# Stage boundaries of a six-layer fp32 network: dilated input scaled early, last gate tiles in quarters, weight sums moved, projections begun early

## The edit

- `mix3`: ScalarE writes the gain-scaled, residue-ordered input H tile by tile as the residual gets complete; the root is no longer in H. It is multiplied into the two rotation tables (DC, DS) for queries and keys, and per token (`RC`, turned by small products) into the values when they leave PSUM. The square sum moves behind the first raw products, and GpSimd makes the first dilated weight sums before its last square addition.
- The last pair of gate tiles of each embedding layer goes through gate, multiplication and addition in four quarters (`last_gates`), each as soon as its products are there.
- In the norms with modulated gains ahead of a Strassen stage (`ffn0`, `ffn1`) the second weight sum and the input differences move behind the eight scaled tiles.
- `even_out` begins its first tile, and `dil_out` its first two, with the seven input tiles that are complete, before and between the last head's products; the first weights of `dil_out` are loaded earlier.
- ScalarE preloads one table set with both the logarithm and the exponential.

```diff
--- before.py
+++ after.py
@@ -253,7 +253,7 @@
     ple = ([cut(big, 1024 * i, 4, LAT // 2) for i in range(5)],) + mlp[1:]
-    m["PJ"] = cut(big, 5120, KD, LAT)
+    m["PJ"], m["RSP"] = cut(big, 5120, KD, LAT), cut(big, 23552, LAT)
     m["STR"] = {"up0": (up_sums, up_weights, up_parts),
@@ -310,9 +310,10 @@
 SUMS = KD - 2
+GATE_PIECES = KD + 2
 MM_COUNT = {n: KD + i for i, n in enumerate(NORMS)}
 ACC_COUNT = {n: SUMS * i for i, n in enumerate(NORMS)}
-LATE = ("mix2", "mlp2", "ple2", "mlp3", "ple3")
+LATE = ("mix2", "mlp2", "ple2", "mix3", "mlp3", "ple3")
 SC_ORDER = [c for k in range(KD) for c in (KD + k, 2 * KD + k, k)]
@@ -672,7 +673,14 @@
                 dil_head(h, False)
-            cols_phase("dil_out", a["attn_w_o_2"], 2, first_free=all_done("dil"))
+            def last_values_done(sl):
+                if sl == 0:
+                    sp.wait_ge(buf_full[1], BUFS["dil_out"] - 1)
+                else:
+                    for q in range(2):
+                        sp.wait_ge(buf_full[q], BUFS["dil_out"])
+            cols_phase("dil_out", a["attn_w_o_2"], 2, first_free=last_values_done)
             mlp_up_phase(1, "dil_out")
@@ -710,7 +718,19 @@
-            def cols_phase(name, iters, width, src=H, norm_of=None, conv=False):
+            def begun(name, n, k0, k1, width):
+                if k0 == 0:
+                    pe.wait_ge(ring_full[0], 32 * (FILLS[name] + 1))
+                    pe.wait_ge(buf_free[n], BUFS[name])
+                for k in range(k0, k1):
+                    for u, v in parts(width):
+                        last = mm(psl[:, n, u:v], WC[0][:, k, n * P:(n + 1) * P], O[:, k, u:v], start=(k == 0),
+                                  stop=(k == KD - 1))
+                if k1 == KD:
+                    last.then_inc(buf_full[n], 1)
+            def cols_phase(name, iters, width, src=H, norm_of=None, conv=False, ahead=0):
@@ -720,6 +740,9 @@
                             head = first and sl == n == 0
+                            if first and sl == 0 and n < ahead:
+                                begun(name, n, KD - 1, KD, width)
+                                continue
                             product(n, b + 2 * i + sl, [(WC[sl][:, k, n * P:(n + 1) * P], src[:, k, :])
@@ -1200,10 +1223,14 @@
             pe.wait_ge(s.r_u_out, 12 * H_EVEN)
+            pe.wait_ge(s.r_state, 12 * H_EVEN)
+            pe.wait_ge(s.r_o, 12 * H_EVEN)
+            pe.wait_ge(s.o_new, 2 * H_EVEN - 1)
+            begun("even_out", 0, 0, 2, T)
             delta_out_sums(H_EVEN - 1, whole(psc))
-
+            begun("even_out", 0, 2, KD - 1, T)
             pe.wait_ge(s.o_new, 2 * H_EVEN)
-            cols_phase("even_out", 2, T, O)
+            cols_phase("even_out", 2, T, O, ahead=1)
             square_sum("ffn0", T)
@@ -1352,13 +1379,12 @@
                 projection(1, psc[:, LAT:1024])
-                strassen(name, LAT, f"ple{2 + l}", between=later, own=KD * l)
+                strassen(name, LAT, f"ple{2 + l}", over=l == 1, between=later, own=KD * l)
...
-            square_sum("mix3", LAT)
             f, b = FILLS["dil"], BUFS["dil"]
@@ -1436,6 +1462,7 @@
                         raw_products()
+                        square_sum("mix3", LAT)
                     pe.wait_ge(s.u_free, 3 * e)
@@ -1447,6 +1474,11 @@
                         dil_turn(before, 2 * g + 1)
+                    if first:
+                        pe.wait_ge(s.l_rs, 1)
+                        for t in range(NRES):
+                            last = mm(psd[:, t:t + 1], m["RSP"][:, t * P:(t + 1) * P], ident[:, 0:1], start=True, stop=True)
+                        last.then_inc(s.l_rs, 1)
                     return e
@@ -1476,12 +1508,16 @@
                 dil_head(h, h - 1)
+            pe.wait_ge(s.l_o, 7)
+            begun("dil_out", 0, 0, KD - 1, LAT)
             for i in range(4):
                 dil_turn(7, i)
+                if i == 3:
+                    begun("dil_out", 1, 0, KD - 1, LAT)
                 dil_values(7, i)
             pe.wait_ge(s.l_o, 8)
-            cols_phase("dil_out", 2, LAT, O)
+            cols_phase("dil_out", 2, LAT, O, ahead=2)
             mlp(1)
@@ -1524,7 +1560,7 @@
             def logs():
-                act.preload_act_table(ACT.Ln)
+                act.preload_act_table_set("natural_log_exp_and_others")
@@ -1615,6 +1651,7 @@
             fn(m["e_beta"], m["gt"][:, :, 0:8], ACT.Sigmoid).then_inc(s.g_act, 1)
+            logs()
             chain(fn(m["e_la"], m["e_la"], ACT.Exp))
@@ -1963,6 +2000,15 @@
+                def gate(piece, t, x, y):
+                    act.wait_ge(s.ple_rs, GATE_PIECES * l + piece + 1)
+                    fn(m["GT"][:, t, x:y], m["GT"][:, t, x:y], ACT.Sigmoid).then_inc(s.ple_gate, 1)
+                def dil_input(k):
+                    act.wait_ge(s.x_ple, k + 1)
+                    fn(tiles(H[:, k, 0:LAT]), by_residue(X[:, k, 0:LAT]), ACT.Identity,
+                       scale=m["v_norm_mix_2"][:, KD + k:KD + k + 1]).then_inc(s.h_new, 1)
                 def gates(i, sl):
@@ -1971,9 +2017,17 @@
                             projected(c, psc[:, 0:LAT])
-                    for c in (2 * u, 2 * u + 1):
-                        act.wait_ge(s.ple_rs, KD * l + c + 1)
-                        fn(m["GT"][:, c % 2, :], m["GT"][:, c % 2, :], ACT.Sigmoid).then_inc(s.ple_gate, 1)
+                    if u == KD // 2 - 1:
+                        for p, (t, x, y) in enumerate(((0, LAT // 2, LAT), (1, 0, LAT // 2), (0, 0, LAT // 2),
+                                                       (1, LAT // 2, LAT))):
+                            if l == 0 and p == 2:
+                                act.wait_ge(s.u_m, made(STRASSEN[ple][1] + u, 2))
+                                for k in range(KD - 2):
+                                    dil_input(k)
+                            gate(2 * u + p, t, x, y)
+                    else:
+                        for c in (2 * u, 2 * u + 1):
+                            gate(c, c % 2, 0, LAT)
                     if l == 0 and u == 2:
@@ -1981,6 +2035,8 @@
                 for c in (KD - 2, KD - 1):
+                    if l == 0:
+                        dil_input(c)
                     square_of(after, LAT, c)
@@ -2020,10 +2076,14 @@
                     output(before)
-                act.wait_ge(buf_full[0], b + 2 * h + 1)
-                fn(m["DV"][:, 0, :], psl[:, 0, 0:LAT], ACT.Copy).then_inc(buf_free[0], 1)
-                act.wait_ge(buf_full[0], b + 2 * h + 2)
-                fn(m["DV"][:, 2, 0:256], psl[:, 0, 0:256], ACT.Copy).then_inc(buf_free[0], 1)
+                if before is None:
+                    act.wait_ge(s.l_rs, 3)
+                for g, n in ((0, 4), (2, 2)):
+                    act.wait_ge(buf_full[0], b + 2 * h + 1 + g // 2)
+                    for t in range(n):
+                        c = slice(t * P, (t + 1) * P)
+                        last = fn(m["DV"][:, g, c], psl[:, 0, c], ACT.Identity, scale=m["RC"][:, t:t + 1])
+                    last.then_inc(buf_free[0], 1)
                 for i in range(4):
@@ -2059,16 +2119,16 @@
                     weight_sums(strassen, 0, 0)
-                    weight_sums(strassen, 0, 1)
                 dve.wait_ge(s.n_rs, n + 1)
...
                     last.then_inc(s.n_scaled if name in MODS else s.h_new, 1)
-                    if strassen is not None and k in (2, 4, 6, 7):
-                        input_differences(strassen, name, width, (k - 1) // 2)
                 if strassen is not None:
+                    for j in range(KD // 2):
+                        input_differences(strassen, name, width, j)
                     input_sums(strassen, width)
+                    weight_sums(strassen, 0, 1)
@@ -2600,6 +2660,50 @@
+            def scaled_gate(i, x, y):
+                tt(m["GT"][:, i, x:y], m["GT"][:, i, x:y], RS[:, 0, x:y], mul).then_inc(s.ple_rs, 1)
+            def embed(l, c, x, y, piece):
+                dve.wait_ge(s.ple_gate, GATE_PIECES * l + piece + 1)
+                dve.wait_ge(s.ple_out, KD * l + c + 1)
+                chain(tt(TMP[:, c % 2, x:y], m["GT"][:, c % 2, x:y], m["PJ"][:, c, x:y], mul))
+                return tt(X[:, c, x:y], X[:, c, x:y], TMP[:, c % 2, x:y], add)
+            def last_gates(l, u):
+                _, base, ev, _ = STRASSEN[f"ple{l}"]
+                hw, n, o, c = LAT // 2, base + u, ev + u, 2 * u
+                c3, c4, d, e = m["STR"]["ple0"][2]
+                m1, m2, _, _, m5, m6, m7 = (v[:, 0:hw] for v in m["PROD"])
+                t1, t2 = (m["GT"][:, i, :] for i in range(2))
+                dve.wait_ge(s.u_copy, 2 * o + 1)
+                dve.wait_ge(s.u_m, made(n, 5))
+                chain(tt(t1[:, hw:LAT], m5, c3, add))
+                dve.wait_ge(s.u_copy, 2 * o + 2)
+                tt(d, c4, m5, sub).then_inc(s.u_free, 1)
+                scaled_gate(0, hw, LAT)
+                dve.wait_ge(s.u_m, made(n, 2))
+                chain(tt(t2[:, 0:hw], m2, c4, add))
```

(67 more changed lines are left out.)

## The program it belongs to

```python
def rmsnorm(x, g):
    xf = x.astype(jnp.float32)
    y = xf * lax.rsqrt(jnp.mean(xf * xf, axis=-1, keepdims=True) + RMS_EPS)
    return (y * g.astype(jnp.float32)).astype(x.dtype)
...
def dilated_attention_mixer(h, positions, w_qkv, w_o):
    qkv = (h @ w_qkv).reshape(b_, s_, 3, g_ * hh, dh)
    q = partial_rotary(qkv[:, :, 0], positions).reshape(b_, s_, g_, hh, dh)
    k = partial_rotary(qkv[:, :, 1], positions).reshape(b_, s_, g_, hh, dh)
    v = qkv[:, :, 2].reshape(b_, s_, g_, hh, dh)
    ...
    weights = jax.nn.softmax(jnp.stack(lses, axis=0), axis=0)
    o = jnp.sum(weights[..., None] * jnp.stack(outs, axis=0), axis=0)
    return o.reshape(b_, s_, hh * dh).astype(h.dtype) @ w_o
...
# first network, each of its two layers
        h = rms_norm(x, norm_mix[l]) * (1.0 + sc_m) + sh_m
        ...
        x = x + g_m * o
        hf = rms_norm(x, norm_ffn[l]) * (1.0 + sc_f) + sh_f
        x = x + g_f * swiglu(hf, ffn_w_in[l], ffn_w_out[l])
...
# second network
    for i in range(DEPTH):
        hn = rmsnorm(h, norm_mix[i])
        ...
        h = h + mixed
        h = h + squared_relu_mlp(rmsnorm(h, norm_mlp[i]), mlp_w_up[i], mlp_w_down[i])
        ple_gate = jax.nn.sigmoid(rmsnorm(h, norm_ple[i]) @ ple_w_gate[i])
        h = h + ple_gate * (p[i].astype(h.dtype) @ ple_w_proj[i])
    return rmsnorm(h, norm_final)
```

## The kernel as it stood

| | |
|---|---|
| time, median of 3 | 4280.03 us (4280.0 to 4283.89) |
| profiled execution: its time, its span | 4280.43 us, 4278.6 us |
| PE (TensorE) busy | 4074.5 us, 95% |
| PEld (weight loads) busy | 3043.8 us, 71% |
| DVE (VectorE) busy | 2085.4 us, 49% |
| ACT (ScalarE) busy | 813.7 us, 19% |
| POOL (GpSimd) busy | 787.8 us, 18% |
| DMA | 309.47 MB, mean 72 GB/s |
| mean granted TensorE clock | 0.98 |
| chain that ended last | PE 88%, DVE 6%, ACT 2%, issue 2%, DMA 1% |

### One profiled run, no edit

One profiled execution on the slowest core, in us unless ns is written; L12 is line 12 of the kernel. 1 busy time (PEld: TensorE's weight loads), 2 busy tenths in 40 slices (PEclk: granted clock), 3 DMA queues, 4 the chain that ended last, 5 costly groups with the idle time before them and its releaser, 6 DMA issues.

```text
span 4278.6 us, 48437 instructions
## 1 busy us (share of the span) xinstructions
PE 4074.5 (95%) x18496; PEld 3043.8 (71%) x18496; DVE 2085.4 (49%) x3595; ACT 813.7 (19%) x1339; POOL 787.8 (18%) x672
## 2 busy tenths in 40 slices
PE   8999988898999999999899999999989999999998
PEld 4455577864555555555788886888868989768886
DVE  1133256624444631442556575654566565545545
ACT  2233344412110002552110010000111111110002
POOL 0037744510000300000002000220023131111200
PEclk9999999999999999999999999999989999999999
DMA  4234300001222113111232232222212222222221
GB/s 169 100 135 148 108 21 1 31 20 50 59 59 59 54 64 74 30 30 49 79 88 76 91 82 79 85 93 95 80 53 70 59 69 59 64 79 88 94 89 59
DMA packets 390735, 309.47 MB, mean 72 GB/s; under 512 B 24016, under 2 KB 360272, under 8 KB 390480
## 3 DMA queue, kind: packets, MB, share of 16 engines
q1 hardware_dynamic: 390608, 307.73, 23.3%
HBM read 305.60 MB, written 2.10 MB: 72 GB/s over the span
## 4 chain that ended last, share of the span: by engine, by line
PE 88%; DVE 6%; ACT 2%; issue 2%; DMA 1%; POOL 0%; SPq 0%; DVEq 0%; POOLq 0%; ACTq 0%
PE ps_lin L819 17%; PE ps_lin L709 12%; PE ps_lin L756 9%; PE ps_d L819 8%; PE ps_lin L1412 5%; PE ps_lin L692 5%; PE ps_d L756 4%; PE ps_c L819 4%; PE ps_d L692 3%; PE ps_lin L928 2%; PE ps_c L756 2%; PE ps_d L1226 2%; PE ps_lin L1138 2%; PE ps_c L692 2%; PE ps_lin L1117 1%
## 5 line engine op out<-in xcount | busy, mean ns | idle before, releaser
L709 PE MATMUL ps_lin<-mixed,ring 128*128 128x512 f32 (+1 forms) x640 | 251.4, 555 | 7.2 <-DVE mixed L2418 5.3
L709 PE MATMUL ps_lin<-hid_in,ring 128*128 128x512 f32 (+1 forms) x768 | 254.2, 490 | 3.9 <-ACT hid_in L1592 3.2
L819 PE MATMUL ps_lin<-hid_in,mixed 128*128 128x384 f32 (+1 forms) x704 | 206.2, 446 | 25.3 <-ACT hid_in L1592 25.3
L819 PE MATMUL ps_lin<-arena,ring 128*128 128x256 f32 (+1 forms) x832 | 226.2, 425 | 1.1 <-DVE arena L2082 1.1
L709 PEld LDWEIGHTS ps_lin<-hid_in,ring 128*128 128x128 f32 x768 | 146.7, 192 | 112.2 <-issue 101.5
L709 PEld LDWEIGHTS ps_lin<-mixed,ring 128*128 128x128 f32 x640 | 122.8, 192 | 134.9 <-issue 121.9
L2919 POOL TENSOR_TENSOR hid_in<-arena 128x256 f32<-128x256 f32 (+1 forms) x60 | 50.1, 864 | 891.8 <-PE ps_d L819 891.8
L756 PE MATMUL ps_lin<-arena,ring 128*128 128x256 f32 (+1 forms) x864 | 214.1, 401 | 0.0
L819 PEld LDWEIGHTS ps_lin<-arena,ring 128*128 128x128 f32 x832 | 157.9, 190 | 64.3 <-issue 3.8
L2106 DVE TENSOR_TENSOR arena<-ring 128x1024 f32<-128x1024 f32 x84 | 119.5, 1423 | 171.2 <-PE ps_d L756 139.9
L2786 POOL TENSOR_TENSOR rstd<-rstd,square 128x512 f32<-128x512 f32 (+1 forms) x50 | 75.6, 1512 | 690.6 <-ACT square L1576 689.7
(11 more groups left out here) (462 smaller groups left out, 7833.0 us busy)
## 6 DMA issues: line engine op xcount, KB each, us to landing
ring<-in_ffn_w_in SPq DMA_DIRECT2D x88, 512.0 KB, 4.6
resid<-in_ada_w SPq DMA_DIRECT2D x20, 2048.0 KB, 7.8
ring<-in_mlp_w_up SPq DMA_DIRECT2D x64, 512.0 KB, 4.5
ring<-in_mlp_w_down SPq DMA_DIRECT2D x64, 512.0 KB, 4.4
ring<-in_attn_w_qkv SPq DMA_DIRECT2D x48, 512.0 KB, 4.9
ring<-in_ffn_w_out SPq DMA_DIRECT2D x32, 512.0 KB, 4.4
ring<-in_even_w_in SPq DMA_DIRECT2D x28, 512.0 KB, 4.8
ring<-in_sc_w_in SPq DMA_DIRECT2D x24, 512.0 KB, 4.7
```

Source lines behind the costliest of these rows:

```text
L709: last = mm(psl[:, par, u:v], lhs, rhs[:, u:v], start=(j == 0), stop=(j == len(pairs) - 1))
L819: last = mm(out, lhs[:, j, :], rhs[:, j, :], start=(j == 0), stop=(j == 3))
```

## On the chip

The edit saved 1.4% of the run time.

The changed kernel takes 4222.53 us (median of 4 runs, 4220.6 to 4229.07) against 4281.96 us for the kernel before in the same session: ratio 0.9863, 95% interval [0.9845, 0.9880]. The profiled spans are 4278.6 and 4222.6 us, 56.0 us apart.

The account below looks back on a forecast made before the run. TensorE, busy for 95% of the span, was taken to bound the kernel, with its idle time between stages to win. The terms summed to 51 us, less 1 for a backlog: 4230 us predicted, range 4218 to 4248 us.

Parts of the forecast that it names:

- The largest term: Before the dilated attention: last step of the first dilated product at about 3134 us, not 3152.18; 16.5 us gained.
- The terms for the two feed-forward layers: Before the two gated feed-forward layers: scaling no longer behind weight sums, nor input differences between the tiles; 6 and 8 us.
- The early output projections: Last output projections, ahead of 897.85 and 3740.84 us: seven of eight steps done inside idle time; 8 and 7.5 us.
- the table set in the neighbourhood stage: An exponential's table load of 1.28 us in each norm goes; 1 to 3 us gained in the neighbourhood stage.
- The end: At the kernel's end: table load gone, together with the quartered tile, 3 us gained.
- The deduction of 1 us for a backlog in the dilated heads: 1 us taken off because VectorE and ScalarE start the dilated heads with a backlog.
- The slower way out: Value copies cut in four and scaled, and late rotation tables, delay each of eight dilated heads 8 us: 4294 us, unlikely.
- The sum: All gains at the ends of stages added up: 51 us, before 1 us is taken off for the backlog.

## Looking back

### Why the prediction was right, and which of its terms were off

**The main cause.** The change shortens the chains between one stage's last product and the next stage's first, during which TensorE stood idle, and leaves nearly all products as they were. The time fell from 4281.96 to 4222.53 us, in the profiled executions by 56.0 us, and the boundaries carry it: 14.7 us before the dilated heads, 13.7 before the two gated feed-forward layers, 10.5 and 8.2 at the two output projections that begin early, 6.1 in the neighbourhood stage and 3.2 at the end. Undoing single parts gave most of these back. With the norm's root (the reciprocal square root that scales a normed input) multiplied into the dilated input by VectorE again, before the first dilated product, the kernel took 4234.36 us and that stretch 107.80 us, as before (107.90; 93.22 with the change). With the old order of VectorE's work ahead of the feed-forward layers (weight sums first, input differences between the scaled tiles) the kernel took 4235.84 us and both stretches went back to within 0.04 us of what they were. Without the early products of the even mixer's output projection it took 4229.34 us, and 8.1 us came back. The early products of the dilated layer's output projection and the quartered tile at the end were not undone alone; what they gave is read from the timelines.

**What bounds the kernel** was read rightly from TensorE's 95%. ScalarE lost 63.9 us of busy time, near the 56 us of the span, but that does not carry the gain: with nothing changed but the shared table set for logarithm and exponential, ScalarE lost 79.8 us and the span 13.1 us (4268.78 us, ratio 0.9971 [0.9959, 0.9982]). Table loads fell from 102 to 41 in both kernels, and most of those that went stood where TensorE did not wait for ScalarE.

**The largest term, 16.5 us before the dilated heads,** measured 14.7. The forecast kept the quartered gates, ScalarE's strided copies of the input and GpSimd's weight sums in the chain, and those are what ends it. It put the last step of the first dilated product 9 us behind the last gate product, from 27.2 before; it came 10.5 us behind, and the square sum, for which 2 us were set, took 1.7. The forecast had no price for engines that meet, and in the changed kernel's timeline they do:

```profile
3092.91 2.55 POOL L3038 TENSOR_TENSOR arena<-ring 128x1024 f32<-128x1024 f32 x1
...
3093.49 0.41 DVE L2692 TENSOR_TENSOR arena<-ps_c,arena 128x256 f32<-128x256 f32 x1
3093.59 6.74 ACT L2009 ACTIVATE hid_in<-resid,cols 128x512 f32<-128x512 f32 x6
3093.82 1.93 DVE L2669 TENSOR_TENSOR arena<-arena 128x256 f32<-128x256 f32 x1
...
3096.84 1.46 POOL L3040 TENSOR_TENSOR arena<-ring 128x512 f32<-128x512 f32 x1
3097.09 1.49 DVE L2669 TENSOR_TENSOR arena<-arena 128x256 f32<-128x256 f32 x1
```

A multiplication with both inputs in SBUF takes 1.93 and 1.49 us beside GpSimd, and 0.42 us later on; the addition with one input in PSUM keeps its 0.41. By the Trainium skill, page "SBUF — State Buffer", section "SBUF: two separate sides", the port pair that VectorE and GpSimd share is an exclusive lock for the whole instruction, which counts for VectorE operations with two SBUF inputs against a GpSimd operation that reads SBUF. This trace agrees: the two multiplications end 0.29 and 0.28 us behind the GpSimd instructions that they meet. The kernel before paid for the same collision (three input tiles took VectorE 6.69 us there, 3.64 without GpSimd at work). With the dilated input made late again, letting GpSimd wait for VectorE's input tiles took that stretch from 107.80 to 102.60 us, so 5.2 of the 14.6 us between the late and the early input were the collision, and 9.4 were not. In the changed kernel ScalarE, with its six strided tiles (6.74 us), holds the next gate until 3100.3 us as well, so what separating the engines would bring there was not tried and stays open.

**The terms for the two feed-forward layers,** 6 and 8 us, measured 6.4 and 7.3, and the reason held: with the old order the root was ready while VectorE still made, or waited for, weight sums (at the second layer at 2021.67 us, and the first scaled tile at 2026.86).

**The early output projections,** 8 and 7.5 us, measured 10.5 and 8.2. For the even mixer, 8.1 us are the early products, as forecast, and 2.35 us the table set, which the forecast had not put there. For the dilated layer the table set alone gave nothing (119.2 us, 118.8 before, 110.6 with the whole change). Part of the early products' worth is the clock, as forecast: the even mixer's 256 products behind the wait took 85.27 us without early products (mean granted clock 0.63 from 886 to 900 us) and 82.83 us when five steps were computed in the wait only to be thrown away (1.00 in the same window, all of it at the upper of the two levels, 1.2 and 2.4 GHz).

**The term that was mis-sized is the table set in the neighbourhood stage:** 1 to 3 us forecast, 6.1 measured, in the full change and with the table set alone. One load is 1.28 us, so the term allowed for one or two of them and for nothing behind them. But at the first heads a wait of 3.28 us became 1.85 and the 16 products behind it went from 8.73 to 7.03 us, at a granted clock of 1.00 where it had been 0.84 (3.3 us in all), and at the last heads waits of 1.75 and 4.71 us became none and 3.89 (2.6 us). The even mixer's heads gained 1.5 us that no term held. Removing one load from the final norm gave 1.28 us. The Trainium skill, page "ScalarE: Activation LUTs", section "What ACT_TABLE_LOAD costs", puts a switch at about 2.66 us with a drain of 1.38 us behind the load; here the exponential starts at the end of the load (4268.61 + 1.28, next start 4269.91), so this trace shows the 1.28 us alone, and the measurement decides.

**The end,** 3 us, measured 3.2: 1.3 for the table, and by difference 1.9 for the quartered tile.

**The deduction of 1 us for a backlog in the dilated heads** was not needed: they take 503.3 us, 503.2 before, although ScalarE now takes its share of the values out of PSUM in six scaled pieces. The slower way out, a delay of 8 us in each head, did not happen.

**A loss that no term held,** 1.66 us, came in the first MLP's down projection, and it is the clock. TensorE waits there twice, the second time for VectorE's weight sums, and both waits end at the same moments with and without the change (254.5 and 285.5 us behind the start of the short convolution's output projection). These are the 16 products behind each wait, in the kernel before and in the changed one:

```profile
2862.16 5.38 PE L756 MATMUL ps_lin<-arena 128*128 128x256 f32 x16 [2.58 <-issue]
2893.19 3.72 PE L756 MATMUL ps_lin<-arena 128*128 128x256 f32 x16 [1.48 <-DVE arena L2109]
```

```profile
2830.40 3.69 PE L779 MATMUL ps_lin<-arena 128*128 128x256 f32 x16 [2.58 <-issue]
2861.40 5.41 PE L779 MATMUL ps_lin<-arena 128*128 128x256 f32 x16 [3.14 <-DVE arena L2169]
```

Before, the first 16 ran slow (5.38 us, granted clock 0.68), and their delay vanished in the second wait; with the change the second 16 did (5.41 us, 0.68), and nothing took the delay up. All three traces with the old order of VectorE's work ahead of the feed-forward layers show the first picture. Four of the five with the new order show the second, and the fifth, the one with the late dilated input and the engines not kept apart, has the same waits (2.58 and 3.13 us) and no slow products at all (3.69 and 3.72 us). So equal waits leave the clock up or let it fall, and what decides it here stays open.

**The sum** was 51 us by its terms, and the stretches that they name gave 56.4; beside them 2.1 us were gained and 2.4 lost. The mechanism was right and the largest misses, 1.8 us too much before the dilated heads and some 4 too little in the neighbourhood stage, partly cancelled, which is luck.

### What to carry to other kernels

When one engine is busy for 95% of the span, list its waits at the ends of stages and follow each chain step by step; moving independent work behind the critical step is worth as much as removing it (13.7 us here). Fill such a wait with the part of the next product whose inputs exist: it can save time twice, as work done and as clock kept. When a chain is shortened, look at which engine next door now overlaps it: VectorE steps with two SBUF inputs and GpSimd's work slowed each other here, and a root that was ready 2.0 us earlier brought nothing. Before a microsecond or two is called scatter, compare the granted clock of the stretch in all traces.

### What was not expected of the hardware

The length of a wait alone did not tell whether TensorE's clock falls: one of 3.28 us cost 1.70 us in the 16 products behind it and one of 1.85 us at the same place nothing, but elsewhere waits of 2.58 us, and of 3.13 and 3.14 us, at one and the same place cost 1.7 us in some traces and nothing in others. Beside GpSimd's tensor operations a VectorE step of 0.41 us with both inputs in SBUF took 1.48 to 2.57 us, about as long as the GpSimd instruction that it met (1.44 to 2.58 us). A shared table set took 80 us off ScalarE and moved a kernel that another engine bounds by 13.1 us. The delta heads, unchanged in every kernel here, took between 348.2 and 353.4 us from one trace to the next.
